# A hybrid decoder layer: two groups of 64x64 products of the recurrent mixer spread over four corners, its VectorE and block order changed, and the routing rearranged

### Which function is being tuned?

```python
# one layer, x: (1, 1024, 1024) float32
h = rms_norm(x); p = h @ W_in                  # recurrent r, k, v, w, a, g | attention | gMLP | branch gates
# the recurrent mixer, 16 heads of 64; it is the part that the change acts on most
def step(S, inp):
    r_t, w_t, k_t, v_t, a_t, b_t = inp
    Sa = einsum('bhij,bhj->bhi', S, a_t)
    S = S * w_t[:, :, None, :] + Sa[..., None] * b_t[:, :, None, :] + v_t[..., None] * k_t[:, :, None, :]
    return S, einsum('bhij,bhj->bhi', S, r_t)
y = scan(step, 0, ...)
y = (y - mean(y)) * rsqrt(var(y) + eps) * lnx_w + lnx_b
y = y + sum(r * k * r_k, per head) * v         # the "bonus"
ya = y * g                                     # the gate
# then dilated attention, a gated MLP, and the three branches merged: x = x + merged @ w_out
# mixture of experts: choose 1 of 4 groups, 2 of its 8 experts, sort tokens into blocks, run the experts
x = x + moe(rms_norm(x)); return rms_norm(x)
```

### What does the change do?

Z0 and the last update N5 each write and read all four 64x64 corners of the array instead of two, Z0 for all chunks at once ahead of M6. The bonus sums get banks 3 and 4 (from the second round on) instead of sharing those of v. M5 goes ahead of M4. On VectorE the normalization (`finish`) moves ahead of the chunks, and the rates and decay sums change places. In the routing the token numbers move from the one-hot matrices to the small matrices, so that 16 comparisons become two wide ones; the fillers move, and the second gather goes to the experts' block.

```diff
-ROUTE_SPINS = 12
-TABLE_SPINS = 6
-GATHER_SPINS = 12
+ROUTE_SPINS = 22
...
-        PAIR_ORDER = ("M2", "M1", "M6", "M7", "M4", "M5", "M3")
+        PAIR_ORDER = ("M2", "M1", "M6", "M7", "M5", "M4", "M3")
...
+        def bonus_bank(p):
+
+            return (3, 4) if p else V_BANK
...
             def lora_wa(p):
                 pe.wait_ge(lw_in[0], 16 * p + 16)
                 pe.wait_ge(lw_in[1], 16 * p + 16)
+                if p:
+                    pe.wait_ge(PA["Z0"], 4 * p)
...
             def sum_rk(p):
                 pe.wait_ge(PV["rk2"], 3 * p + 3)
-                pe.wait_ge(PA["v"], 4 * p + 4)
-                head_sums(V_BANK, rn).then_inc(PM["rk"], 1)
+                if p:
+                    pe.wait_ge(PV["kmax"], 2 * p + 2)
+                    pe.wait_ge(PA["Z0"], 4 * p)
+                else:
+                    pe.wait_ge(PA["v"], 4)
+                head_sums(bonus_bank(p), rn).then_inc(PM["rk"], 1)
 
             def lora_g(p, banks=(5, 6)):
                 pe.wait_ge(lw_in[2], 16 * p + 16)
                 if p + 2 < PAIRS:
-                    pe.wait_ge(PV["bonus"], 2 * p + 6)
+                    pe.wait_ge(PA["v"], 4 * p + 12)
...
-            def z0(p, g):
+            def z0(p):
                 pe.wait_ge(PV["G"], 4 * p + 4)
                 pe.wait_ge(PV["vc"], p + 1)
-                if g:
-                    pe.wait_ge(PA["Z0"], 2 * p + 1)
-                else:
-                    pe.wait_ge(PV["UP"], 8 * p + 8)
-                for m in range(GM):
-                    mm = by_half(units(3), m, G[:, g * GM + m, 1, :], TT[:, g * GM + m, 3, :])
+                pe.wait_ge(PV["UP"], 8 * p + 8)
+                pe.wait_ge(PA["TT"], 8 * p + 8)
+                if p + 1 == PAIRS:
+                    pe.wait_ge(side_dve, summed(LAST_WINDOW - 1, "C12"))
+                for x in range(GM):
+                    for g in range(NG):
+                        for c2 in range(2):
+                            m, rows = g * GM + x, rows_of(c2)
+                            mm = pe.matmul(units(3 + c2)[rows_of(1 - c2 if g else c2), x, :], G[rows, m, 1, :], TT[rows, m, 3, :],
+                                           start=True, stop=True)
                 mm.then_inc(PM["Z0"], 1)
...
-                for m in ms:
-                    for c2 in range(2):
-                        mm = pe.matmul(units(2)[rows_of(c2), m % GM, :], Xf[rows_of(1 - c2), m % GM, :], inverse_turned(c2, m),
-                                       start=True, stop=True)
+                for x in range(GM // 2):
+                    for upper in range(2):
+                        for c2 in range(2):
+                            y, r = x + upper * GM // 2, 1 - c2
+                            mm = pe.matmul(units(1 + r)[rows_of(r if upper else c2), y, :], Xf[rows_of(r), y, :],
+                                           inverse_turned(c2, g * GM + y), start=True, stop=True)
                 mm.then_inc(PM["N5"], 1)
                 gap(p, g, 3)
-                pe.wait_ge(PV["N5"], 2 * n + 2)
-                pe.wait_ge(PA["Z0"], 2 * p + 2)
+                pe.wait_ge(PV["N5"], 4 * n + 4)
+                pe.wait_ge(PA["Z0"], 4 * p + 4)
                 if n:
                     pe.wait_ge(PV["Sf"], 8 * n)
+                if g == 0 and p + 1 < PAIRS:
+                    pe.wait_ge(PV["bonus"], 2 * p + 4)
...
                     paired(p + 1, "M1")
-                    z0(p, 0)
+                    z0(p)
                     paired(p + 1, "M6")
                     lora_wa(p + 1)
                     paired(p + 1, "M7")
                     if p:
                         sum_var(p - 1)
+                    paired(p + 1, "M5")
                     paired(p + 1, "M4")
-                    paired(p + 1, "M5")
-                    z0(p, 1)
                     paired(p + 1, "M3")
...
-            def z0(p, g):
-                act.wait_ge(PM["Z0"], 2 * p + g + 1)
-                act.activation(TT[:, g * GM:(g + 1) * GM, 0, :], units(3), ACT.Copy).then_inc(PA["Z0"], 1)
+            def z0(p):
+                act.wait_ge(PM["Z0"], p + 1)
+                for c2 in (1, 0):
+                    for g in range(NG):
+                        act.activation(TT[rows_of(c2), g * GM:(g + 1) * GM, 0, :], units(3 + c2)[rows_of(1 - c2 if g else c2)],
+                                       ACT.Copy).then_inc(PA["Z0"], 1)
...
                 for c2 in range(2):
-                    dve.tensor_tensor(Xf[rows_of(c2), :, :], TN[rows_of(1 - c2), 1 - c2, ms, :], units(2)[rows_of(c2)],
-                                      ALU.add).then_inc(PV["N5"], 1)
+                    for upper in range(2):
+                        r, xs = 1 - c2, slice(upper * GM // 2, (upper + 1) * GM // 2)
+                        dve.tensor_tensor(Xf[rows_of(c2), xs, :], TN[rows_of(r), r, ms, :][:, xs, :],
+                                          units(1 + r)[rows_of(r if upper else c2), xs, :], ALU.add).then_inc(PV["N5"], 1)
...
                     invert(p)
-                    decay_sums(p + 1)
                     if p:
                         variance(p - 1)
-                    rates(p + 1)
+                    decay_sums(p + 1)
                     if p:
                         inverse_deviation(p - 1, 0)
                     pair_add(p + 1, "C22")
                     if p:
                         inverse_deviation(p - 1, 1)
+                    rates(p + 1)
                     pair_add(p + 1, "C12")
                     keys(p + 1)
                     receive(p + 1)
                     bonus_weights(p + 1)
                     norms(p + 1)
+                    if p:
+                        finish(p - 1)
...
             for j in range(2):
-                for t in range(NT):
-                    link(dve.tensor_scalar(hot[:, j, t, :], cst["slot_back"][:, :], nb[:, j, t:t + 1], cst["token_ids"][:, t:t + 1],
-                                           ALU.is_equal, ALU.mult), f"hot{j}{t}")
+                link(dve.tensor_tensor(hot[:, j, :, :], wide(cst["slot_back"][:, :].unsqueeze(1), [P, NT, P]),
+                                       wide(nb[:, j, :].unsqueeze(2), [P, NT, P]), ALU.is_equal), f"hot{j}")
...
+            pool.wait_ge(C, marks["ramp"])
+            for j in range(2):
+                pool.tensor_tensor(numbered[:, j, :, :], ramp[:, j, :, :], wide(cst["token_ids"][:, :].unsqueeze(2), [P, NT, NB + 1]),
+                                   ALU.mult).then_inc(ids_set, 1)
             pool.wait_ge(C, marks["tokens"])
-            for n in range(2):
-                pool.indirect_dma_start(moe["xg"][n][:, :], None, h2_d,
-                                        bass.IndirectOffsetOnAxis(ap=tok_u[:, n:n + 1], axis=0)).then_inc(moe["x_s"][n], 16)
+            pool.indirect_dma_start(moe["xg"][0][:, :], None, h2_d,
+                                    bass.IndirectOffsetOnAxis(ap=tok_u[:, 0:1], axis=0)).then_inc(moe["x_s"][0], 16)
...
             spin(ROUTE_SPINS)
             for j in range(2):
+                pe.wait_ge(ids_set, j + 1)
+                pe.wait_ge(C, marks[f"hot{j}"])
                 for t in range(NT):
-                    pe.wait_ge(C, marks[f"hot{j}{t}"])
-                    mm = pe.matmul(table_pp, hot[:, j, t, :], ramp[:, j, t, :], start=j + t == 0, stop=j == 1 and t == NT - 1)
+                    mm = pe.matmul(table_pp, hot[:, j, t, :], numbered[:, j, t, :], start=j + t == 0, stop=j == 1 and t == NT - 1)
             mm.then_inc(placed, 1)
-            spin(TABLE_SPINS)
...
-            for _ in range(GATHER_SPINS):
-                pe.matmul(pp[:, 7, 0:P], ident[:, :], ident[:, :], start=True, stop=True)
             turn(0)
```

More of the change, by code:

```diff
@@ L703, in ready @@
                         pe.wait_ge(tsums, 4)
+                if name == "M5" and u == LAST_WINDOW:
+                    pe.wait_ge(PA["Z0"], 4 * PAIRS)
                 if name == "M5" and wide and u == 1:
@@ L1013, in _ @@
             paired(0, "M7")
-            for name in ("M4", "M5"):
+            for name in ("M5", "M4"):
                 paired(0, name)
@@ L1030, in _ @@
                     pe.wait_ge(PA["TT"], 8 * p + 8)
-                    side(14)
+                    side(12)
                 if p + 1 < PAIRS:
@@ L1050, in _ @@
                 else:
-                    z0(p, 0)
+                    z0(p)
                     sum_var(p - 1)
-                    side(14)
-                    z0(p, 1)
+                    side(16)
                 for g in range(NG):
@@ L1322, in pair_weight_sums @@
                     pool.wait_ge(PM["UT"], 2 * p - 2)
-                    pool.wait_ge(PV["N5"], 4 * p - 4)
+                    pool.wait_ge(PV["N5"], 8 * p - 8)
                 pool.wait_ge(wt_in[1], 16 * p + 16)
@@ L1341, in _ @@
                     pool.wait_ge(PM["UT"], 2 * p)
-                    pool.wait_ge(PV["N5"], 4 * p)
+                    pool.wait_ge(PV["N5"], 8 * p)
                 for r in range(2):
@@ L1474, in scaled @@
```

(45 more changed lines are left out.)

### What does the profiler show before the change?

How to read it: one execution, slowest core, us unless ns; L and a number is a source line. 1 busy time by engine, 2 the same in 40 slices (tenths; PEclk the granted TensorE clock), 3 DMA queues, 4 the chain that set the end, 5 groups by cost and what they waited for, 6 DMA issues and landing times. The chain is left out here.

```text
span 2572.3 us, 39070 instructions
## 1 busy us (share of the span) xinstructions
PE 2474.2 (96%) x16615; PEld 1341.8 (52%) x16615; DVE 1217.5 (47%) x1975; ACT 561.6 (22%) x935; POOL 97.1 (4%) x96
## 2 busy tenths in 40 slices
PE   9999999999999999999999999999998999999996
PEld 5644556454565454744446976544456444443342
DVE  4545665666575757564675634375335211111013
ACT  3222323223232313121021254321000000000002
POOL 1000000000000000000000000000000000000002
PEclk9999999999999999999999999999998999999998
DMA  4111212121212121122435632352444899999997
GB/s 150 51 36 39 64 47 68 43 68 47 68 43 64 33 78 34 59 66 68 156 91 150 250 105 92 103 185 86 138 164 164 303 389 427 427 428 388 427 428 303
DMA packets 215195, 407.24 MB, mean 158 GB/s; under 512 B 65010, under 2 KB 166892, under 8 KB 202732
## 3 DMA queue, kind: packets, MB, share of 16 engines
q1 hardware_dynamic: 187008, 334.33, 35.8%
q10 hardware_dynamic: 22396, 49.94, 5.2%
q0 software_dynamic: 5616, 20.45, 2.0%
HBM read 329.60 MB, written 68.78 MB: 155 GB/s over the span
## 5 line engine op out<-in xcount | busy, mean ns | idle before, releaser
L3164 PE MATMUL own_pp<-moe_ring,own_xT 128*128 128x512 f32 (+1 forms) x608 | 242.7, 599 | 2.6 <-DVE own_xT L3303 2.6
L3335 DVE COPY own_hidT<-own_pp 128x512 f32<-128x512 f32 x23 | 15.9, 692 | 291.5 <-PE own_pp L3173 291.5
L3164 PEld LDWEIGHTS own_pp<-moe_ring,own_xT 128*128 128x128 f32 (+1 forms) x608 | 94.2, 172 | 110.9 <-issue 107.4
L3187 PE MATMUL own_pp<-moe_ring,own_hidT 128*64 128x512 f32 (+1 forms) x384 | 127.1, 594 | 0.8 <-DVE own_hidT L3335 0.8
L730 PE MATMUL rwkv_pp<-mix_hT,rwkv_side_raw 128*128 128x512 f32 x240 | 115.6, 616 | 7.1 <-DMA rwkv_side_raw<-w_in 3.3
L2916 PE MATMUL out_pp<-moe_ring,mix_hT 128*128 128x512 f32 x256 | 114.4, 597 | 3.3 <-DVEq L173 3.3
L730 PE MATMUL rwkv_pp<-rwkv_TS,rwkv_side_sum 128*128 128x512 f32 x240 | 109.9, 601 | 6.1 <-DVE rwkv_side_zx L1411 6.1
L661 PE MATMUL rwkv_pp<-mix_hT,rwkv_wt_kv 128*128 128x512 f32 x256 | 113.3, 595 | 0.0
L730 PE MATMUL rwkv_pp<-rwkv_TS,rwkv_side_raw 128*128 128x512 f32 x240 | 110.6, 603 | 0.0
L1646 DVE TENSOR_TENSOR rwkv_Sf<-rwkv_pp,rwkv_LY 128x64 f32<-128x64 f32 x128 | 28.8, 225 | 160.7 <-PE rwkv_pp L993 160.7
L2272 PE MATMUL attn_pp<-att_yC,attn_wp 128*128 128x512 f32 x224 | 100.7, 597 | 0.0
(11 more groups left out here) (481 smaller groups left out, 4495.1 us busy)
## 6 DMA issues: line engine op xcount, KB each, us to landing
moe_ring<-moe_w SPq DMA_DIRECT2D x54, 2048.0 KB, 26.0
mix_yAB<-moe_w SPq DMA_DIRECT2D x18, 2048.0 KB, 25.7
mix_hT<-moe_w SPq DMA_DIRECT2D x16, 2048.0 KB, 26.7
rwkv_side_raw<-w_in SPq DMA_DIRECT2D x20, 1024.0 KB, 5.6
s_y<-mix_yAB SPq DMA_DIRECT2D x24, 512.0 KB, 11.3
moe_ring<-moe_w ACTq DMA_DIRECT2D x6, 2048.0 KB, 9.0
s_y<-own_yo ACTq DMA_DIRECT2D x23, 512.0 KB, 10.2
rwkv_wt_kv<-w_in SPq DMA_DIRECT2D x16, 512.0 KB, 4.1
```

Source lines behind the costliest of these rows:

```text
L3164: mm = pe.matmul(pp[at, bank, :], xT[n % 2][:, kt, at], weights(w, n, h)[0][:, kt, :], start=kt == 0, stop=kt == KT - 1)
L3187: mm = pe.matmul(pp[at, 6 + c, :], hidT[:, j, at], weights("w2", n, h)[0][:, j, c * HALF:(c + 1) * HALF], start=j == 0, stop=j == FF // P - 1)
L3335: dve.tensor_copy(hidT[:, :, :].rearrange("p k s -> p (k s)"), pp[:, 4, :]).then_inc(hidT_s, 1)
```

### What were the times without the change?

| what | value |
|---|---|
| time, median of 3 runs | 2577.46 us (2575.2 to 2580.45) |
| profiled execution, its own time | 2574.14 us, span 2572.3 us |
| TensorE busy | 2474.2 us, 96% |
| VectorE, ScalarE busy | 1217.5 us (47%), 561.6 us (22%) |
| TensorE in the stretch 390 to 650 us (mixer) | 253.8 of 260 us busy |
| TensorE waits for the bonus product (line 666), whole run | 3.4 us, 6 times |
| TensorE waits for ScalarE's v (line 793), whole run | 2.6 us, 6 times |

### Faster or slower?

The kernel now needs 1.4% less time.

The kernel takes 2541.89 us (median of 4 runs, 2539.54 to 2546.34) against 2577.92 us for the kernel before (2575.2 to 2580.45). The ratio is 0.9862, with a 95% interval of 0.9851 to 0.9874: 36.0 us faster, and 32.5 to 38.4 us by the interval. TensorE is busy 2454.2 us of the span of 2544.5 us, 96% as before, and 20.0 us less than before.

What follows compares the result with a forecast made beforehand. TensorE, busy 96% of the span, was taken to bound the kernel. Products 18.4, waits 3.4 + 2.6, returning waits -2 and routing 2 sum to 24.4 us: 2577.5 to about 2553 us, range 2544 to 2563.

Steps and rivals of the forecast that it cites:

- the routing at 2 us: Routing: two wide comparisons win little, the 4.54 us of fillers before the first turn go, the gather then shows; 2 us won.
- the products: Recurrent mixer, 64x64 products of Z0 and the last update: four corners halve both groups, 18.4 us off TensorE's own time.
- the 4.15 us before Xf: VectorE in the mixer's rounds: idle 4.15 us before Xf, room for three moved normalization steps (1.22 + 0.81 + 1.22 us).
- the finer operations: VectorE in the mixer: its finer operations were said to lie beside TensorE's side products; no separate size given.
- The waits for the bonus banks and for v: Mixer: TensorE's waits before the gate product (3.4 us) and before the bonus sums, for ScalarE's copy of v (2.6 us), go.
- waits that come back elsewhere: Some of the removed waits were expected to return in other places, an estimated 2 us taken off the gain.
- their 6.84 us: Routing: table products behind the comparisons take 6.84 us of TensorE and start only after a half is ready; little won.
- the gather would show behind those fillers: Before the experts' first turn: with the 4.54 us of filler products gone, the gather behind them shows; no separate size.
- the slower start: Start of the experts: TensorE may be slower for some microseconds after it stood idle.
- The strongest way to the other side: Mixer: moved normalization and early Z0 cost TensorE 3.5 us in eight rounds, cold routing clock 5 us; 2586 us, slower 0.03.

### Why the direction was right and the size too small

The prediction was 2553 us, 24.4 us faster, with a range down to 2544; measured were 2541.89 us. The direction was right, the gain was half as large again as forecast, and the time lies 2.1 us outside the range. Two steps failed. The sum had no term for the waits of TensorE that VectorE's new order takes away (8.6 us measured), and it put the routing at 2 us (6.7 measured). A third error went the other way: the products were sized too high, which hid a part of the other two.

The main cause of the measured gain is TensorE time and TensorE waits taken out of the recurrent mixer, with a second part in the routing. The changed mixer with the routing of before took 2551.81 us against about 2578 us, so the mixer is worth some 26 us of the 36. In the traces seven of its eight rounds went from 947.0 to 919.1 us: TensorE is busy 14.4 us less and idle 13.4 us less in them. The 27.9 us fall into three parts, if what the single parts cost when put back adds up.

- **The 64x64 products in four corners: 10.4 us of the seven rounds.** The prediction had halved both groups, Z0 and the last update, 18.4 us over eight rounds. Put back into two corners, one bank at a time, they made the seven rounds 10.4 us and the kernel 12.9 to 15.1 us longer. Put back into two corners with two banks, by turning two loops, they made the seven rounds only 5.4 us longer; so about half of the part came with the corners, and the other half with writing two banks and the reads that go with it. The mechanism was right and the size too high: Z0 did halve (18.4 to 9.3 us), the last update only came to 11.1 us, and of Z0's gain 1.7 us came with making it in one block at its new place.
- **VectorE's order in the second half of the chunks: 8.6 us of the seven rounds.** This is the term that the sum left out. The prediction looked for VectorE's slack in one place, the 4.15 us before Xf, and said that the finer operations lie beside the side products. It did not ask for whom TensorE waits in the other half. The list of waits of the kernel before had the answer: 6.1 us in 5 places and 1.9 us in 2 for VectorE's addition of a side product (C11), which stood behind three steps of up to 1.21 us that can come later. With these steps put back ahead of it, and nothing else, the same 6.1 and 1.9 us came back, the seven rounds took 8.6 us more, and the kernel took 2553.49 us.
- **The rest: 8.9 us** (27.9 - 10.4 - 8.6). The waits for the bonus banks and for v, 3.4 + 2.6 us before, are absent from the changed trace; these 6.0 us were sized rightly. Z0's block (1.7 us over eight rounds) and a shorter wait for VectorE's `rwkv_RA` (2.7 to 1.8 us) may make up most of the other 2.9. That own banks and the new order bring the 6.0 us is read from the two traces; it was not tried alone.

The prediction had set 2 us aside for waits that come back elsewhere. In the seven rounds none did that the profile puts to another engine; one pause of 1.71 us, for which it names no releaser, stands amid the products that make LY (1.11 us there before). In the last round one did: TensorE waits 1.70 us for ScalarE's copy of Z0 ahead of a side product, and the round, which gets shorter products too, takes 140.8 to 144.2 us in the five traces that have both groups of products in four corners, against 140.1 before. The profiled execution of the changed kernel itself has the longest of these, with a granted clock of 0.77 over its first 15 us where the kernel before had 0.90 over 17, and that is part of why the two profiles differ by 27.8 us only.

**The routing was mis-sized: 2 us in the prediction, 6.7 us in the stretch from the first table product (32 products sort the tokens into the expert blocks) to the first product of an expert with its second matrix w2, 9.9 us between the medians with and without it.** In the traces the 6.7 us are three parts.

- **The table products: 3.2 us.** Here the step that failed was that their 6.84 us were read as TensorE's own pace, so that the two wide comparisons could bring little. In the trace of before those products have a median of 413 ns against 275 ns after; TensorE had stood idle 3.39 us, and the clock granted over them was 0.63, a mix of the 1.2 and 2.4 GHz levels. With 22 fillers ahead of them, where 12 stood, TensorE does not stand idle, the clock is 1.00, and they take 3.67 us. With 12 fillers and all else as changed they took 7.03 us at 0.50. The Trainium skill, page "TensorE: Matmul & The Clock Gate", Part 1, says that the slow clock is the default state and that activity lifts it; these traces agree, with 0.50 behind 4.13 us of idle time and 1.00 behind unbroken fillers.
- **The second gather: 2.7 us.** The sum has no term for it. A gather fetches the tokens of an expert block from memory; before, two stood in the routing block, and the change moves the second into the experts' block. From the end of the table products to the last landing of a gather the two kernels with both gathers in the routing block take 7.9 and 8.0 us, the six with one 5.0 to 5.2 us, and TensorE's first product in the experts' block follows 0.36 to 0.41 us behind that landing in all eight. Moving the gather alone was not tried.
- **The fillers at the start of the experts: 0.8 us.** Without them the experts' first step, the turn of the gathered tokens, comes 4.4 us sooner, but it takes 0.9 us more up to the first expert product, and the first 32 expert products take 16.73 us, 2.7 us more, at a granted clock of 0.59 over their first 6.8 us.

The prediction feared that the gather would show behind those fillers once they were gone. It stands ahead of them, in both kernels, and the changed one waits for a single gather. The other fear, the slower start, came true. With the removed fillers put back and 22 fillers ahead of the table the stretch is 45.7 us against 46.6, so their removal brings nothing once the clock is up; the ten more fillers bring 2.1 us of the 6.7.

The parts in the traces are 27.9 us (seven rounds) and 6.7 us (routing), less 0.7 to 4.1 us in the last round, 30.5 to 33.9 us; the interval of the measured gain is 32.5 to 38.4. What the medians have beyond that was in no trace and stays open.

The strongest way to the other side, that the moved normalization and the early Z0 hold TensorE up by 3.5 us a round, did not occur: VectorE is still idle 0.79 us before Xf.

### What carries over to other kernels?

When one engine is busy 96% of the time, go through its whole list of waits, also the short ones, and ask of each which operation of the releasing engine stood ahead of the one waited for and could come later: 1.2 us in five places and 0.9 us in two were worth nearly as much here as a rearrangement of a thousand products. Before a duration is taken as an engine's pace, compare its nanoseconds with the same shape elsewhere in the trace and look at the granted clock of that stretch. Fillers that keep the clock up pay where real work follows at once, and taking fillers away is no gain where a gather holds up the next stage anyway. Follow such a transfer to its landing: it can set the start of a stage that the list of waits puts to something else.

### What did the runs show of the hardware?

- 64x64 products in two corners cost 36 ns apiece in the last update when both corners write one bank (18.4 us for 512) and 30 ns when they write two banks (15.6 us); four corners with two banks cost 22 ns there and 18 ns in Z0. In Z0, made in one block, two corners cost 33 ns with one bank (16.7 us) and 30 ns with two (15.3 us). The Trainium skill, page "TensorEngine Tiling (Array Packing)", Gotcha 1, says that different row tiles cannot access the same bank at the same time. The numbers agree that one bank costs time; how much overlap is left with one bank no run here shows.
- The same 12 records of fillers took 6.15 us in the kernel before and 3.46 us behind table products at the full clock. The granted clock over them was 0.55 before and 1.00 there, so whether fillers are dear depends on the clock.
